# The low parts of V move from GpSimd to VectorE, and V's cut on ScalarE moves ahead of the gelu

## The chip, the cores and the metric

The kernel runs on one core of a Trainium2 chip. A core has five engines, each with a queue of its own that it works off in order: TensorE (PE; its weight loads are listed apart as PEld), VectorE (DVE), ScalarE (ACT), GpSimd (POOL) and SyncE (SP), which here only issues transfers. Engines wait for each other by semaphores alone. The metric is the device time of one execution in microseconds, as a median of several runs.

## The reference

One layer of a hybrid decoder, for 528 prompt tokens (16 of them meta tokens) and 8 sample tokens: RWKV-7 time mixing beside differential attention, merged by gates, and behind them a mixer of small experts (PEER). The change lies in this last part:

```
    q = (x @ lp['peer_wq']).reshape(N, PEER_HEADS, 2, PEER_DHALF)
    ...
    def block(args):
        xb, ib, gb = args
        hid = jnp.einsum('td,thkd->thk', xb, u_tab[ib]).astype(F32)
        hid = jax.nn.gelu(hid, approximate=False) * gb
        return jnp.einsum('thk,thkd->td', hid.astype(xb.dtype), v_tab[ib])
```

There are 128x128 = 16384 experts, each a row of 1024 numbers in the table U and one in V. A token takes 8 heads times 16 experts.

## The kernel before

For 392 of the 520 tokens that are put out the kernel does not gather: `peer_experts` goes through all experts densely, as 64 pairs of blocks of 128 experts, and a matrix M of gates, zero nearly everywhere, picks the few that count. For a pair, U is turned by transposes (`turn`, into PSUM tile pU), multiplied with the tokens (`product_u`, into pH), sent through gelu, multiplied with M (`gate`, giving G), and multiplied with V (`product_v`, eight products n = 0 to 7 into four tiles pV); the function `add` then adds each pV to the accumulator (tile keep_xT). The other 128 tokens are done by gathering: GpSimd fetches rows of U and later of V by indirect transfers (`gather`), 128 of each table, into ten buffers, and VectorE uses each (`use_row`).

Products run in a rounded format (fp32r) with three terms, so every operand is split in two. The high part is a copy by ScalarE (UH by `cut_u`, VH by `cut_v`, GH by `cut_g`); the low part is the operand less its high part (UL by `rest_u` on VectorE from PSUM, GL by `rest_g` and VL by `rest_v` on GpSimd).

The order is written out by hand, for each engine, in bodies. Body m works on three pairs at once: p = Pair(m) is in `product_v` and `add`, q = Pair(m+1) in `product_u`, gelu, gating and the cuts of G and V, and r = Pair(m+2) in `turn`, `cut_u` and `rest_u`, and its loads are issued. Twenty of the pairs are `early`: their hidden values were worked out in a stage before and are loaded from memory, so they have neither `turn` nor `product_u`. This makes three kinds of bodies, called so from here on:

- A: q is early. There is no `product_u`, but r's turns. Bodies 3, 6, ..., 60.
- B: neither q nor r is early. Bodies 0, 1, 4, 7, ..., 61.
- C: r is early. There is `product_u`, but no turns. Bodies 2, 5, ..., 59.

So they come as A, B, C, A, B, C. TensorE's order in a body is `product_u` of q (48 products), then the eight `product_v` of p (6 products each), with one of r's four turns ahead of every second of them. VectorE's order is the two gatings of q, and then r's `rest_u` and p's `add` in TensorE's order, with the rows to use spread among the adds: in B and C five to seven rows, in A one or two, in body 32 (a C) none. Rows 0 to 127 are of U, the first half of the stage, and the others of V, the second half. GpSimd's order in a body is VL of q, the two GL of q, and then as many gathers as VectorE uses rows.

What waits for what, where the change touches it: a turn waits until VectorE has made UL from the pU tile that it writes, so the third turn waits for the first `rest_u` of the same body; `gate` waits for gelu; the second half's gelu stands on ScalarE behind the cut of G's first half, which waits for the first `gate`; `product_v` waits for VL and GL of its pair, which were made one body earlier; the load of V into a buffer waits for the VL made from it; `cut_v` waits for the landing of V and for all eight `product_v` of the pair two before.

Of the kernel before, what the change touches and what calls it, by code (L numbers as in the profile page):

```python
# [13 lines left out]
F32 = mybir.dt.float32  # L14
# [3 lines left out]
ALU = mybir.AluOpType  # L18
# [99 lines left out]
def sc(nc):  # L118
    return nc.scalar.activation
# [2194 lines left out]
def peer_experts(nc, ins, c, xh, xl, mscr, mlast, acc, xs, ys, rows_of, gate_of, spare, hscr):  # L2314


    NQ = KEYS // 2
# [8 lines left out]
    with Stage(nc, "experts") as s:  # L2326
        U = [s.sb(f"U{b}", [P, 2, D]) for b in range(2)]
        V = [s.sb(f"V{b}", [P, 2, D]) for b in range(2)]
# [3 lines left out]
        VH = [s.sb(f"VH{b}", [P, 2, D], F32R) for b in range(2)]  # L2332
        VL = [s.sb(f"VL{b}", [P, 2, D], F32R) for b in range(2)]
# [12 lines left out]
        turned, u_hi, u_lo, hidden, gelued, gated, g_hi, g_lo, v_hi, v_lo, summed, added = (  # L2346
            s.sem(n) for n in ("turned", "u_hi", "u_lo", "hidden", "gelued", "gated", "g_hi", "g_lo", "v_hi", "v_lo",
                               "summed", "added"))
# [44 lines left out]
        def schedule(eng, first, body, tail, between=None):  # L2393

            first()
            for m in range(2):
                body(Pair(m), Pair(m + 1), Pair(m + 2))
            for lo, hi in ((0, 5), (5, 10)):
                with eng.Fori(lo, hi) as i:
                    for off in range(2, 2 + PERIOD):  # L2400
                        body(Pair(off, i), Pair(off + 1, i), Pair(off + 2, i))
                if lo == 0 and between:
                    between()
            tail()

        def share(n):

            return 0 if n == TURN else 1 if Pair(n + 1).early else 5

        def until(n):  # L2410

            lo, hi, k = (0, TURN, 0) if n <= TURN else (TURN + 1, NB, K)
            return k + sum(share(m) for m in range(lo, n)) * K // sum(share(m) for m in range(lo, hi))
# [22 lines left out]
        @blk.sync  # L2436
        def _(sp):
            schedule(sp, lambda: (load(sp, Pair(0)), load(sp, Pair(1))), lambda p, q, r: load(sp, r), lambda: None)
# [59 lines left out]
        def cut_u(act, q, st):  # L2498
            e, a = st // 2, st % 2
            act.wait_ge(turned, q.ucount(4, st + 1))  # L2500
            if q.uafter(1):
                act.wait_ge(hidden, q.ucount(2, e - 1))
            sc(nc)(UH[e][:, 4 * a:4 * a + 4, :], pU[a][:, :, :], ACT.Copy).then_inc(u_hi, 1)  # L2503

        def cut_v(act, q):
            act.wait_ge(v_in[q.b], q.loads())
            if q.after(2):
                act.wait_ge(summed, q.count(ND, -ND))
            sc(nc)(VH[q.b][:, :, :], V[q.b][:, :, :], ACT.Copy).then_inc(v_hi, 1)  # L2509

        def gelu(act, q, e):

            if q.early:
                act.wait_ge(u_in[q.b], q.loads())
                act.wait_ge(gated, q.count(2, e - 1))
                sc(nc)(pH[e][:, 0:DT], U[q.b][:, e, 0:DT], ACT.Gelu).then_inc(gelued, 1)
            else:
                act.wait_ge(hidden, q.ucount(2, e + 1))
                sc(nc)(pH[e][:, 0:DT], pH[e][:, 0:DT], ACT.Gelu).then_inc(gelued, 1)  # L2519

        def cut_g(act, q, e):
            act.wait_ge(gated, q.count(2, e + 1))
            if q.after(2):
                act.wait_ge(summed, q.count(ND, -ND))
            sc(nc)(GH[q.b][:, e, :], G[e][:, :], ACT.Copy).then_inc(g_hi, 1)  # L2525

        @blk.scalar
        def _(act):
            def hidden_values(q):
                gelu(act, q, 0)  # L2530
                cut_v(act, q)
                cut_g(act, q, 0)
                gelu(act, q, 1)

            def first():
                for st in range(4):
                    cut_u(act, Pair(0), st)
                hidden_values(Pair(0))
                cut_g(act, Pair(0), 1)
                for st in range(4):  # L2540
                    cut_u(act, Pair(1), st)

            def body(p, q, r):
                hidden_values(q)
                if not r.early:
                    cut_u(act, r, 0)
                cut_g(act, q, 1)
                if not r.early:
                    for st in range(1, 4):
                        cut_u(act, r, st)  # L2550

            def between():
                act.wait_ge(spent, K)
                sc(nc)(hid[:, :], hid[:, :], ACT.Gelu).then_inc(own, 1)

            def tail():
                hidden_values(Pair(NQ - 1))
                cut_g(act, Pair(NQ - 1), 1)

            schedule(act, first, body, tail, between)  # L2560


        def rest_g(pool, q, e):
            pool.wait_ge(g_hi, q.count(2, e + 1))
            nc.gpsimd.tensor_tensor(GL[q.b][:, e, :], G[e][:, :], GH[q.b][:, e, :].bitcast(F32), ALU.subtract).then_inc(g_lo, 1)  # L2565

        def rest_v(pool, q):
            pool.wait_ge(v_hi, q.count(1, 1))
            nc.gpsimd.tensor_tensor(VL[q.b][:, :, :], V[q.b][:, :, :], VH[q.b][:, :, :].bitcast(F32), ALU.subtract).then_inc(v_lo, 1)  # L2569

        def gather(pool, n):
            table = ins["peer_u"] if n < K else ins["peer_v"]
            if n >= SLOTS:
# [4 lines left out]
        @blk.gpsimd  # L2578
        def _(pool):
            def all_of(q):  # L2580
                rest_v(pool, q)
                rest_g(pool, q, 0)
                rest_g(pool, q, 1)

            for n in range(SLOTS):
                gather(pool, n)
            all_of(Pair(0))
            for m in range(NB):
                all_of(Pair(m + 1))
                for n in range(until(m) + SLOTS, min(2 * K, until(m + 1) + SLOTS)):  # L2590
                    gather(pool, n)
            all_of(Pair(NQ - 1))


        def rest_u(dve, q, st):
            e, a = st // 2, st % 2
            dve.wait_ge(u_hi, q.ucount(4, st + 1))
            nc.vector.tensor_tensor(UL[e][:, 4 * a:4 * a + 4, :], pU[a][:, :, :], UH[e][:, 4 * a:4 * a + 4, :].bitcast(F32),  # L2598
                                    ALU.subtract).then_inc(u_lo, 1)

        def gate(dve, q, e):
            dve.wait_ge(m_in[q.b], q.loads(2))
# [9 lines left out]
        def use_row(dve, n):  # L2612

            dve.wait_ge(landed[n % SLOTS], 16 * (n // SLOTS + 1))
            if n < K:
                nc.vector.scalar_tensor_tensor(out=row[n % SLOTS], in0=row[n % SLOTS], scalar=1.0, in1=xs[:, :],
                                               op0=ALU.mult, op1=ALU.mult, accum_out=hid[:, n:n + 1]).then_inc(spent, 1)
            else:
                if n == K:
                    dve.wait_ge(own, 1)  # L2620
                    nc.vector.tensor_tensor(hid[:, :], hid[:, :], gate_of[:, :], ALU.mult).then_inc(own, 1)
                    dve.wait_ge(own, 2)
                else:
                    dve.wait_ge(spent, n)
                nc.vector.scalar_tensor_tensor(out=ys[:, :], in0=row[n % SLOTS], scalar=hid[:, n - K:n - K + 1], in1=ys[:, :],
                                               op0=ALU.mult, op1=ALU.add).then_inc(spent, 1)

        @blk.vector
        def _(dve):
            dve.sem_inc(added, 4)  # L2630
            nc.vector.memset(ys[:, :], 0.0)
            for st in range(4):
                rest_u(dve, Pair(0), st)
            for e in range(2):
                gate(dve, Pair(0), e)
            for st in range(4):
                rest_u(dve, Pair(1), st)
            for m in range(NB):
                p, q, r = Pair(m), Pair(m + 1), Pair(m + 2)
                mine = list(range(until(m), until(m + 1)))  # L2640
                for e in range(2):
                    gate(dve, q, e)
                for n in range(ND):
                    if n % 2 == 0 and not r.early:
                        rest_u(dve, r, n // 2)
                    add(dve, p, n)
                    for one in mine[n * len(mine) // ND:(n + 1) * len(mine) // ND]:
                        use_row(dve, one)
            for e in range(2):
                gate(dve, Pair(NQ - 1), e)  # L2650
            for p in (NQ - 2, NQ - 1):
                for n in range(ND):
                    add(dve, Pair(p), n)
# [151 lines left out]
```

## Time and profile before

| what | value |
|---|---|
| median of 3 runs | 2651.5 us (2651.25 to 2652.78) |
| the profiled execution | 2648.13 us, its span 2646.7 us |
| mean granted TensorE clock | 0.929 |
| busy share of the span | PE 89%, PEld 78%, DVE 64%, ACT 29%, POOL 34% |
| the stage of `peer_experts` | from about 1556 to 2630 us of the span |

Times in the profile are microseconds from the span's start. A row of the timeline gives the start, the length, the engine, the line, the operation, what it writes and reads, how many it merges, and in brackets the idle time of its engine before it with what ended it ("issue" where nothing in the profile shows it). A row of the waits gives who waited, for whom, the sum in us, the number of times and the longest. A row of the windows gives the stretch and its length, then busy time and number of instructions of PE, PEld, DVE, ACT and POOL, the granted TensorE clock as a share of the full 2.4 GHz, the busy share of the DMA engines and GB/s.

### The profile page before, as it was taken

The page shows a single profiled execution, that of the slowest core. Times are in us where ns is not written, and L with a number is a line of the kernel's source. Part 1 is how long each engine was busy: PE and PEld are TensorE (multiplying, and loading weights), DVE is VectorE, ACT ScalarE, POOL GpSimd, SP SyncE. Part 2 cuts the span into 40 slices and gives each one's busy share as a digit, 9 for nine tenths or more (in the row PEclk, how much of TensorE's full clock was granted, in tenths as well). Part 3 has the DMA queues.
Part 4 walks back from the last instruction along what each step waited for, and adds up shares of the span by engine and source line. Part 5 has one row for each costly group of instructions (what it writes and reads, how often), then busy time and mean ns, then how long its engine had stood idle before and what let it go on. Part 6 is the DMA issues. An engine that isn't in the chain of part 4 may idle for free. (4 is left out here: it accounts for less than half of the span.)

```text
span 2646.7 us, 44935 instructions
## 1 busy us (share of the span) xinstructions
PE 2354.4 (89%) x16971; PEld 2073.1 (78%) x16971; DVE 1700.3 (64%) x3598; ACT 772.8 (29%) x1303; POOL 910.8 (34%) x651
## 2 busy tenths in 40 slices
PE   2999888888869896999989979999999999999988
PEld 2899777766543596776668759999999999989988
DVE  2662555444567342899669726777776668777775
ACT  1422111122322221112257733333333332323331
POOL 2000000000014000223200036777777767777772
PEclk8999988988568898999989989999999999999999
DMA  2223000211248321222317987777787777787871
GB/s 69 72 85 115 13 3 3 64 49 60 62 142 298 113 85 50 59 79 88 114 53 198 225 315 259 277 256 274 272 270 262 263 260 269 262 298 254 285 244 68
DMA packets 252158, 428.95 MB, mean 162 GB/s; under 512 B 81030, under 2 KB 181825, under 8 KB 237282
## 3 DMA queue, kind: packets, MB, share of 16 engines
q1 hardware_dynamic: 206433, 264.20, 31.3%
q0 software_dynamic: 45568, 162.63, 18.0%
q8 instruction: 103, 1.69, 0.3%
q14 instruction: 54, 0.43, 0.1%
HBM read 383.10 MB, written 43.68 MB: 161 GB/s over the span
## 5 line engine op out<-in xcount | busy, mean ns | idle before, releaser
L2469 PE MATMUL experts_pV<-experts_GH,experts_VH 128*128 128x392 f32 x1024 | 370.0, 361 | 0.7 <-DVE keep_xT L2610 0.7
L2469 PE MATMUL experts_pV<-experts_GH,experts_VL 128*128 128x392 f32 x1024 | 353.3, 345 | 0.0
L2469 PE MATMUL experts_pV<-experts_GL,experts_VH 128*128 128x392 f32 x1024 | 353.0, 345 | 0.0
L2569 POOL TENSOR_TENSOR experts_VL<-experts_V,experts_VH 128x2048 fp32r<-128x2048 f32 x64 | 295.3, 4614 | 116.7 <-ACT experts_VH L2509 116.4
L2610 DVE TENSOR_TENSOR keep_xT<-experts_pV,keep_xT 128x392 f32<-128x392 f32 x512 | 276.7, 555 | 39.9 <-PE experts_pV L2469 39.8
L2458 PE MATMUL experts_pH<-keep_xh,experts_UH 128*128 128x392 f32 x704 | 241.4, 343 | 0.0
L2458 PE MATMUL experts_pH<-keep_xl,experts_UH 128*128 128x392 f32 x704 | 240.0, 341 | 0.0
L2458 PE MATMUL experts_pH<-keep_xh,experts_UL 128*128 128x392 f32 x704 | 239.5, 340 | 0.0
L2606 DVE TENSOR_TENSOR experts_G<-experts_pH,experts_M 128x392 f32<-128x392 f32 x128 | 72.0, 563 | 250.6 <-ACT experts_pH L2519 134.9
L1260 POOL IOTA att_dist<- 128x528 f32 x1 | 0.6, 572 | 633.4 <-POOLq L73 633.4
L2469 PEld LDWEIGHTS experts_pV<-experts_GH,experts_VH 128*128 128x128 f32 x1024 | 196.2, 192 | 5.9 <-DVE keep_xT L2610 4.0
L2469 PEld LDWEIGHTS experts_pV<-experts_GL,experts_VH 128*128 128x128 f32 x1024 | 196.7, 192 | 0.0
L2469 PEld LDWEIGHTS experts_pV<-experts_GH,experts_VL 128*128 128x128 f32 x1024 | 196.3, 192 | 0.0
L2565 POOL TENSOR_TENSOR experts_GL<-experts_G,experts_GH 128x392 fp32r<-128x392 f32 x128 | 175.3, 1393 | 2.8 <-ACT experts_GH L2525 2.8
L2509 ACT ACTIVATE experts_VH<-experts_V 128x2048 fp32r<-128x2048 f32 x64 | 122.4, 1912 | 130.7 <-PE experts_pV L2469 130.7
L2503 ACT ACTIVATE experts_UH<-experts_pU 128x512 fp32r<-128x512 f32 x176 | 104.5, 595 | 186.5 <-PE experts_pU L2448 186.5
L2448 PE MATMUL experts_pU<-keep_ident,experts_U 128*128 128x128 f32 x704 | 110.0, 281 | 53.4 <-DVE experts_UL L2598 45.5
L2448 PEld LDWEIGHTS experts_pU<-keep_ident,experts_U 128*128 128x128 f32 x704 | 88.8, 144 | 66.9 <-DVE experts_UL L2598 52.5
L2519 ACT ACTIVATE experts_pH<-experts_pH 128x392 f32<-128x392 f32 x88 | 42.4, 482 | 314.1 <-PE experts_pH L2458 314.1
L2458 PEld LDWEIGHTS experts_pH<-keep_xh,experts_UL 128*128 128x128 f32 x704 | 132.6, 188 | 0.0
L2458 PEld LDWEIGHTS experts_pH<-keep_xl,experts_UH 128*128 128x128 f32 x704 | 132.4, 188 | 0.0
L2458 PEld LDWEIGHTS experts_pH<-keep_xh,experts_UH 128*128 128x128 f32 x704 | 132.4, 188 | 0.0
(432 smaller groups left out, 5330.8 us busy)
## 6 DMA issues: line engine op xcount, KB each, us to landing
experts_V<-in_peer_v SPq DMA_DIRECT2D x64, 1024.0 KB, 6.7
experts_U<-in_peer_u SPq DMA_DIRECT2D x44, 1024.0 KB, 8.4
scratch_gates<-spread_M SPq DMA_DIRECT2D x3, 7680.0 KB, 35.6
experts_M<-scratch_gates SPq DMA_DIRECT2D x64, 360.0 KB, 3.1
keep_K<-in_cache_k SPq DMA_DIRECT2D x64, 256.0 KB, 3.5
keep_V<-in_cache_v POOLq DMA_DIRECT2D x64, 256.0 KB, 3.9
front_w<-in_w_in SPq DMA_DIRECT2D x30, 512.0 KB, 3.9
pick_U<-in_peer_u SPq DMA_DIRECT2D x24, 512.0 KB, 4.2
```

What stands on the lines that cost most here:

```text
L1260: nc.gpsimd.iota(dist[:, :], pattern=[[-1, WM]], base=META + 3 * P, channel_multiplier=1, allow_small_or_imprecise_dtypes=True).then_inc(b ...
L2448: last = nc.tensor.transpose(pU[a][:, k, :], U[q.b][:, e, (4 * a + k) * P:(4 * a + k + 1) * P], c["ident"][:, :])
L2458: last = nc.tensor.matmul(pH[e][:, 0:DT], u[e][:, k, :], x[:, k, :], start=(k == 0 and n == 0), stop=(k == KD - 1 and n == 2))
L2469: last = nc.tensor.matmul(pV[n % 4][:, 0:DT], l, r, start=(t == 0), stop=(t == 5))
L2503: sc(nc)(UH[e][:, 4 * a:4 * a + 4, :], pU[a][:, :, :], ACT.Copy).then_inc(u_hi, 1)
L2509: sc(nc)(VH[q.b][:, :, :], V[q.b][:, :, :], ACT.Copy).then_inc(v_hi, 1)
L2519: sc(nc)(pH[e][:, 0:DT], pH[e][:, 0:DT], ACT.Gelu).then_inc(gelued, 1)
L2565: nc.gpsimd.tensor_tensor(GL[q.b][:, e, :], G[e][:, :], GH[q.b][:, e, :].bitcast(F32), ALU.subtract).then_inc(g_lo, 1)
L2569: nc.gpsimd.tensor_tensor(VL[q.b][:, :, :], V[q.b][:, :, :], VH[q.b][:, :, :].bitcast(F32), ALU.subtract).then_inc(v_lo, 1)
L2606: nc.vector.tensor_tensor(G[e][:, :], pH[e][:, 0:DT], M[q.b][:, e, :], ALU.mult).then_inc(gated, 1)
L2610: nc.vector.tensor_tensor(acc[:, n, 0:DT], pV[n % 4][:, 0:DT], acc[:, n, 0:DT], ALU.add).then_inc(added, 1)
```

## The change

`rest_v`, the subtraction that makes VL, is taken out of GpSimd's queue and put into VectorE's, ahead of the first `gate` of its pair. On ScalarE `cut_v`, which makes VH, comes ahead of the first gelu of its pair and no longer behind it. Semaphores and their counts stay as they are.

```diff
             def hidden_values(q):
+                cut_v(act, q)
                 gelu(act, q, 0)
-                cut_v(act, q)
                 cut_g(act, q, 0)
                 gelu(act, q, 1)
...
-        def rest_v(pool, q):
-            pool.wait_ge(v_hi, q.count(1, 1))
-            nc.gpsimd.tensor_tensor(VL[q.b][:, :, :], V[q.b][:, :, :], VH[q.b][:, :, :].bitcast(F32), ALU.subtract).then_inc(v_lo, 1)
-
...
             def all_of(q):
-                rest_v(pool, q)
                 rest_g(pool, q, 0)
                 rest_g(pool, q, 1)
...
+        def rest_v(dve, q):
+            dve.wait_ge(v_hi, q.count(1, 1))
+            nc.vector.tensor_tensor(VL[q.b][:, :, :], V[q.b][:, :, :], VH[q.b][:, :, :].bitcast(F32), ALU.subtract).then_inc(v_lo, 1)
...
+            rest_v(dve, Pair(0))
             for e in range(2):
                 gate(dve, Pair(0), e)
...
                 mine = list(range(until(m), until(m + 1)))
+                rest_v(dve, q)
                 for e in range(2):
                     gate(dve, q, e)
...
+            rest_v(dve, Pair(NQ - 1))
             for e in range(2):
                 gate(dve, Pair(NQ - 1), e)
```

VectorE at the end of body 5 (a C) and the start of body 6 (an A), before the change. The gating is experts_G, `rest_u` is experts_UL, `add` is keep_xT, `use_row` is the one that writes experts_hid; line numbers are those of the kernel before.

```order
L2616 SCALAR_TENSOR_TENSOR experts_row,experts_hid<-experts_row,keep_xs 128x1024
L2610 TENSOR_TENSOR keep_xT<-experts_pV,keep_xT 128x392
L2616 SCALAR_TENSOR_TENSOR experts_row,experts_hid<-experts_row,keep_xs 128x1024
L2606 TENSOR_TENSOR experts_G<-experts_pH,experts_M 128x392 x2
L2598 TENSOR_TENSOR experts_UL<-experts_pU,experts_UH 128x512
L2610 TENSOR_TENSOR keep_xT<-experts_pV,keep_xT 128x392 x2
L2598 TENSOR_TENSOR experts_UL<-experts_pU,experts_UH 128x512
```

The same place of VectorE's queue after the change; line numbers are those of the changed kernel, and experts_VL is `rest_v`.

```order
L2615 SCALAR_TENSOR_TENSOR experts_row,experts_hid<-experts_row,keep_xs 128x1024
L2609 TENSOR_TENSOR keep_xT<-experts_pV,keep_xT 128x392
L2615 SCALAR_TENSOR_TENSOR experts_row,experts_hid<-experts_row,keep_xs 128x1024
L2598 TENSOR_TENSOR experts_VL<-experts_V,experts_VH 128x2048
L2605 TENSOR_TENSOR experts_G<-experts_pH,experts_M 128x392 x2
L2593 TENSOR_TENSOR experts_UL<-experts_pU,experts_UH 128x512
L2609 TENSOR_TENSOR keep_xT<-experts_pV,keep_xT 128x392 x2
L2593 TENSOR_TENSOR experts_UL<-experts_pU,experts_UH 128x512
```

One instruction of 128x2048 now stands between the last row of the C body and the gating of the A body; the rest is as it was.

ScalarE in body 3 (an A), the change against the kernel before. The gelu of an early pair reads experts_U and writes experts_pH, `cut_v` writes experts_VH, `cut_g` experts_GH; REGISTER_ALU rows work out the count that a wait needs.

```order
-L2514 REGISTER_ALU
-L2516 ACTIVATE experts_pH<-experts_U 128x392
-L2508 REGISTER_ALU
-L2509 ACTIVATE experts_VH<-experts_V 128x2048
+L2506 REGISTER_ALU
+L2508 REGISTER_ALU
+L2509 ACTIVATE experts_VH<-experts_V 128x2048
+L2516 ACTIVATE experts_pH<-experts_U 128x392
 L2522 REGISTER_ALU
 L2525 ACTIVATE experts_GH<-experts_G 128x392
```

The cut of V and the first gelu have changed places; the cut of G's first half stays behind both.

## Rows read from the trace of the kernel before

**Rows 1.** Waits of TensorE's weight loads, first half of the stage, 1590 to 2130.
```profile
PEld experts_pU L2448 <- DVE experts_UL L2598: 18.8, 10, 2.6
```
**Rows 2.** Waits of TensorE's weight loads, second half, 2130 to 2620.
```profile
PEld experts_pU L2448 <- DVE experts_UL L2598: 30.2, 9, 7.6
PEld experts_pV L2469 <- DVE keep_xT L2610: 4.0, 15, 0.7
```
**Rows 3.** Windows, cut at first product_v weight loads: C, A, A, A, A, C, A, A.
```profile
1670.56:1679.59 9.03, 9.03 (x53) 8.99 (x53) 7.59 (x13) 1.47 (x4) 8.59 (x5) 1.00 0.60 180
1679.59:1700.01 20.42, 19.17 (x114) 18.67 (x113) 12.60 (x24) 8.35 (x12) 14.21 (x9) 1.00 0.83 295
...
1775.29:1798.27 22.98, 20.75 (x114) 20.19 (x113) 13.68 (x26) 8.35 (x12) 15.83 (x10) 0.93 0.82 286
1969.27:1990.67 21.40, 19.16 (x115) 18.67 (x114) 14.68 (x26) 8.35 (x12) 15.89 (x10) 1.00 0.88 308
2114.22:2133.14 18.92, 18.92 (x115) 18.78 (x114) 9.97 (x18) 8.18 (x12) 9.63 (x5) 1.00 0.53 183
2202.72:2212.05 9.33, 9.33 (x54) 8.99 (x53) 7.89 (x10) 1.70 (x4) 8.88 (x5) 1.00 0.70 217
2212.05:2235.51 23.46, 20.93 (x112) 20.14 (x112) 18.46 (x23) 8.11 (x12) 16.27 (x11) 0.93 0.85 299
2567.15:2595.10 27.95, 20.65 (x112) 19.99 (x112) 19.07 (x22) 8.18 (x12) 12.09 (x7) 0.88 0.46 162
```
**Rows 4.** Timeline of VectorE, second half: C from 2202.72, A from 2212.05.
```profile
2203.67 0.57 DVE L2606 TENSOR_TENSOR experts_G<-experts_pH,experts_M 128x392 f32<-128x392 f32 x1 [3.60 <-issue]
...
2205.72 2.16 DVE L2625 SCALAR_TENSOR_TENSOR keep_ys<-experts_row,experts_hid,keep_ys 128x1024 f32<-128x1024 f32 x1
...
2208.27 1.58 DVE L2625 SCALAR_TENSOR_TENSOR keep_ys<-experts_row,experts_hid,keep_ys 128x1024 f32<-128x1024 f32 x1
...
2215.73 1.27 DVE L2625 SCALAR_TENSOR_TENSOR keep_ys<-keep_xn,experts_hid,keep_ys 128x1024 f32<-128x1024 f32 x1
2216.93 0.55 DVE L2606 TENSOR_TENSOR experts_G<-experts_pH,experts_M 128x392 f32<-128x392 f32 x1
2218.52 0.57 DVE L2606 TENSOR_TENSOR experts_G<-experts_pH,experts_M 128x392 f32<-128x392 f32 x1 [1.04 <-issue]
2219.00 0.68 DVE L2598 TENSOR_TENSOR experts_UL<-experts_pU,experts_UH 128x512 fp32r<-128x512 f32 x1
```
**Rows 5.** Timeline of TensorE's weight loads, the same A body.
```profile
2219.73 0.31 PEld L2448 LDWEIGHTS experts_pU<-keep_ident,experts_U 128*128 128x128 f32 x3 [2.86 <-DVE experts_UL L2598]
```
**Rows 6.** Lines of use_row: shortest, median and longest in ns, first and last start.
```profile
L2616 DVE SCALAR_TENSOR_TENSOR experts_row<-experts_row,keep_xs x76: 1204/1208/2973, 1595.5 to 2100.5; 128x1024 f32<-128x1024 f32 x76
L2625 DVE SCALAR_TENSOR_TENSOR keep_ys<-experts_row,experts_hid,keep_ys x76: 1265/1271/6047, 2125.2 to 2610.3; 128x1024 f32<-128x1024 f32 x76
```
**Rows 7.** Timeline of VectorE, first half, the C body from 1670.56.
```profile
1675.68 2.07 DVE L2616 SCALAR_TENSOR_TENSOR keep_xn<-keep_xn,keep_xs 128x1024 f32<-128x1024 f32 x1
```
**Rows 8.** Timeline of GpSimd, the stretch of rows 4.
```profile
2201.18 4.62 POOL L2569 TENSOR_TENSOR experts_VL<-experts_V,experts_VH 128x2048 fp32r<-128x2048 f32 x1 [0.37 <-ACT experts_VH L2509]
2205.76 3.01 POOL L2565 TENSOR_TENSOR experts_GL<-experts_G,experts_GH 128x392 fp32r<-128x392 f32 x2
...
2214.78 1.37 POOL L2575 DMA_INDIRECT keep_xn<-in_peer_v,keep_rows_of  x1 [0.31 <-issue]
```
**Rows 9.** Groups of VectorE by form: busy us, mean ns of one, idle before.
```profile
L556 DVE TENSOR_TENSOR front_wl<-front_w,front_wh 128x1024 fp32r<-128x1024 f32 x30 | 36.8, 1225 | 67.2 <-ACT front_wh L511 66.7
L1552 DVE TENSOR_TENSOR keep_K<-keep_K,dec_Q 128x4096 f32<-128x4096 f32 x8 | 35.4, 4425 | 11.6 <-DMA keep_K<-in_cache_k 11.1 <-issue 0.3
```
**Rows 10.** Timeline of VectorE, the last row before the A at 2567.15 gates.
```profile
2570.83 6.05 DVE L2625 SCALAR_TENSOR_TENSOR keep_ys<-experts_row,experts_hid,keep_ys 128x1024 f32<-128x1024 f32 x1
```
**Rows 11.** Timeline of VectorE, the first gating of a B body.
```profile
1696.15 0.57 DVE L2606 TENSOR_TENSOR experts_G<-experts_pH,experts_M 128x392 f32<-128x392 f32 x1 [3.15 <-issue]
```
**Rows 12.** Timeline of ScalarE, the cut of V in the A body from 2212.05.
```profile
2211.75 1.92 ACT L2509 ACTIVATE experts_VH<-experts_V 128x2048 fp32r<-128x2048 f32 x1 [6.56 <-PE experts_pV L2469]
```

## The prediction, made before the changed kernel ran

> **What bounds the kernel now.** The change touches the last large stage alone, from 1556 to 2630 us of the span, where 64 pairs of expert blocks are worked off. So I first read who waits for whom in it, TensorE's weight loads first, since they are TensorE's own order of work. In the first half of the stage they idle 18.8 us in 10 places [rows 1], in the second 30.2 us in 9 places, and 4.0 us more in small waits for the adds [rows 2]. Every one of these waits is for VectorE: the transposes `turn` of U wait for a low part UL. No row names GpSimd or ScalarE.
>
> Then I cut the stage at the first `product_v` weight load of each body, and took the windows [rows 3]. The reader is to see that only A bodies lose time. The A at 2114.22, between the halves, has no rows to use and takes 18.92 us, with TensorE busy throughout. A bodies of the first half take 20.42 us (most) or 21.40 and 22.98, those of the second 23.46 (most). C bodies take 9.03 to 9.33, near the 9.03 of full work.
>
> Third, VectorE's timeline from a C body into the A behind it [rows 4]. Its queue is in order and it comes late. In C TensorE needs only 9 us, while VectorE has 8 adds and 5 or 6 rows of `use_row`. At 2216.93, 4.9 us into A, VectorE gets to the first gating; the second follows 1.04 us after the first's end, since ScalarE's cut of G and its gelu lie between; the first UL starts at 2219.00 and ends about 2219.7. That is when TensorE resumes, after 2.86 us of waiting [rows 5]. **So a microsecond put ahead of the gating in A is a microsecond of TensorE**, and so is one taken away.
>
> Fourth, why VectorE is late. A `use_row` takes 1.21 us in the first half and 1.27 in the second when nothing disturbs it (medians in [rows 6]). In C the first ones take 2.16 and 1.58 [rows 4], or 2.07 in the first half [rows 7], while GpSimd runs the low parts of V (4.62 us) and of G (3.01 us for two) [rows 8]. Such stretching is in C and hardly elsewhere on the path.
>
> **The change, part by part.** *Removed from GpSimd:* 64 low parts of V at about 4.62 us each [rows 8]. Nothing on TensorE waits for them [rows 1, 2]: a pair's low part is used one body later. What the removal gives is the relief of VectorE's rows in C. Second half: (2.16-1.27)+(1.58-1.27)=1.20 us. The low part of G's second half still runs there. It follows the second gating, which ends at 2204.24, by a cut of about 0.5 us, and takes about 1.0, so until about 2205.85; the first row starts at 2205.72 [rows 4]. I take off 0.15: relief 1.05. First half: 2.07-1.21=0.86, less 0.15: 0.7. One row before the A at 2567.15 takes 6.05 us [rows 10], 4.78 too much, and is freed as well.
>
> *Added on VectorE:* 64 subtractions of 128x2048, both inputs in SBUF, output fp32r. No row has this size. The same form at 1024 takes 1.225 us, and 4096 take 4.425 [rows 9], so 2048 take 1.225+1024*(4.425-1.225)/3072=2.29 us; the next instruction starts 0.07 us before the shown end (2215.73+1.27 against 2216.93), so 2.22 on the queue. Bounds: 1.15 if it ran at double rate, which neither row shows, and 2.29 and one hold by GpSimd (about 1.0) above. I take 2.22.
>
> The Trainium skill, GPSIMD Engine Reference, section 4.1 Engine selection, says that elementwise work on two inputs belongs on VectorE, GpSimd being about half as fast. The rows agree on the ratio (4.62 to an estimated 2.29), and by that rule 64 times 2.3 us, 148 us of engine time, would be saved. That is a gain of the kernel only where GpSimd is waited for, which no row here shows.
>
> Where do the 2.22 us fall? *In B:* VectorE idles 3.15 us before the first gating [rows 11]; they fit, if the high part is ready. Hence ScalarE's part of the change: `cut_v` now starts with the body, beside `product_u`, and is done 1.9 us later [rows 12]. *In C:* the first gating has no idle time before it, but the second waits 3.60 us for `product_u` [rows 4]. A first gating 2.22 us later still leaves 1.4, of which the cut of G takes 0.5. Cost nothing in both; without those waits it would be 2.22 us each. *In A:* there is no `product_u`, and gate 0 starts right at the end of the last row [rows 4]. `cut_v` ends about 1.6 us into the body [rows 12], before VectorE arrives, so it is no wait; gelu, now behind it, is done long before gate 0 too. But nothing hides the 2.22 us: they are **in full on the path, 20 times**. SP's loads of V wait for the low part; it comes no later anywhere but by a few us in A, and the loads are issued a body ahead.
>
> The sum over stalls: 10 A of the first half, 2.22-0.7=+1.5 each: +15. The A at 2114.22: the low part can't start before `cut_v` (1.9), so 1.9+2.22+2.75 (gate 0 to UL's end, as from 2216.93) = 6.9, while TensorE arrives at about 4.8 (2219.73 less the wait of 2.86 [rows 5], from 2212.05): +2. Eight A of the second half, 2.22-1.05=+1.17 each: +9.4. The A at 2567.15: 2.22-1.05-4.78=-3.6. Together +23.
>
> *The clock.* Two A bodies of the same work take 22.98 us at a granted clock of 0.93, and 21.40 at 1.00 [rows 3]: part of the one ran at 1.2 instead of 2.4 GHz, worth about 1.5 us. Of the 12 A bodies with waits over 2.5 us 9 show it, of the 8 with shorter waits none. After the change 19 have waits over 2.5 us. At the same 9 in 12 that is 14 falls instead of 9: +7; bounds 9 (+0) and 19 (+15).
>
> Sum +30 us. The profiled execution took 2648.1 us (span 2646.7), 3.4 under the median of 2651.5; the sum against it is 2678, against the median **2681**.
>
> **Rivals.** *Slower still (0.10):* the new subtraction is itself held by GpSimd in A. It starts as VectorE's last row frees a gather, which takes about 0.9 us alone. At 0.9 us in 20 A bodies, +18: 2699; if the relief in C fails as well (10*0.7+8*1.05=15), 2714. Against it: the row at 2215.73, beside the gather at 2214.78, keeps 1.27 [rows 4, 8], and so does the median row [rows 6], and the low parts of G of that pair come only after gate 0. The Trainium skill, SBUF, section Who interferes with whom, says that a VectorE instruction with two SBUF inputs and a GpSimd instruction that reads SBUF lock each other out, one that only writes does not. By it a gather that reads would hold the subtraction; the 1.27 speaks against that.
>
> *No change (0.05):* the subtraction runs at double rate, 1.15 us. Then the A bodies lose 0.45 and 0.1, the sum of stalls is about +2, and the time 2653. The 1.225 us of the same form at half the size speaks against it.
>
> *Faster (0.06):* the low part costs nothing in A, because UL there waits for something that doesn't hang on VectorE's queue: ScalarE's cut of U, say, behind its gelu. Then only the relief is left, 10*0.7+8*1.05+5.8=21, and some falls of the clock: about 2625. It decides from a cost under the relief, 0.7 to 1.05 us. Against it: UL starts at 2219.00, right behind gate 1, whose wait of 1.04 hangs on gate 0.
>
> **How the numbers follow.** The forecast has 0.79. Its own bounds are +23 (no further falls of the clock) to +38, and +45 if the rows of C gain nothing; a clock that never falls would give +10. The range 2664 to 2699 takes in most of this and the single hold of the slower rival, and leaves out no more than 2 in 10. Within 0.2% (5 us, about what a measurement of this kernel can tell from no change): 0.05. Faster by more: 0.06. Slower by more: 0.89.
>
> **What would show it.** VectorE has 64 instructions of about 2.29 us, GpSimd is about 295 us less busy; rows in C are at 1.2 to 1.3 us; A bodies take about 23 in the first half and 24 to 24.5 in the second, B stays at 18.4, C at 9.0. TensorE's wait for UL rises from 18.8 to about 36 and from 30.2 to about 36. Wrong would be: rows in C still stretched; waits before gating in B or C that have moved onto TensorE; or an A body that starts its gating no later than before.

## The result, and the profile after

The changed kernel takes **2685.5 us** (median of 5 runs, 2683.67 to 2687.12); the kernel before takes 2651.5 on the same chip. The ratio of the two kernels' runs is 1.0138 with a 95% interval of 1.0119 to 1.0157 (the two medians alone give 1.0128): slower by 34 us. The profiled execution took 2686.15 us, its span is 2684.8 (38.1 over that of before), and its mean granted clock is 0.921 instead of 0.929. GpSimd's busy time fell from 910.8 to 598.3 us.

TensorE's weight loads, who waited for whom in the stage, first half and second half (the answer to rows 1 and 2: total us, times, longest):

```profile
PEld experts_pU L2448 <- DVE experts_UL L2593: 34.9, 11, 4.1
...
PEld experts_pU L2448 <- DVE experts_UL L2593: 39.6, 9, 5.0
...
PEld experts_pV L2469 <- DVE keep_xT L2609: 0.5, 1, 0.5
```

In all 75.0 us where before had 18.8+30.2+4.0=53.0 [rows 1, 2]; again VectorE alone is waited for. The windows, cut as in rows 3: C, A, B of the first half, the A without rows ahead, then C and A of the second half, another A, and the last A:

```profile
1671.89:1680.92 9.03, 9.03 (x53) 8.99 (x53) 7.59 (x15) 1.08 (x3) 3.70 (x4) 1.00 0.69 225
1680.92:1704.21 23.29, 20.67 (x115) 20.23 (x114) 16.51 (x24) 8.95 (x13) 7.88 (x7) 0.93 0.71 248
1704.21:1722.63 18.42, 18.42 (x110) 18.31 (x109) 16.41 (x27) 6.18 (x9) 9.07 (x8) 1.00 0.79 279
2140.15:2161.23 21.08, 19.22 (x115) 18.73 (x114) 14.40 (x20) 8.90 (x13) 5.88 (x4) 1.00 0.47 164
2231.53:2240.59 9.06, 9.06 (x53) 9.02 (x53) 7.62 (x11) 1.14 (x3) 4.61 (x5) 1.00 0.79 251
2240.59:2266.33 25.74, 21.77 (x115) 21.28 (x113) 19.02 (x24) 8.88 (x13) 9.60 (x8) 0.87 0.75 265
2293.72:2318.39 24.67, 20.65 (x114) 20.18 (x113) 17.80 (x23) 8.94 (x13) 10.75 (x7) 0.93 0.72 257
2608.68:2633.10 24.42, 20.41 (x114) 19.97 (x113) 17.89 (x23) 8.94 (x13) 4.02 (x4) 0.93 0.47 172
```

B and C are full of TensorE's work, and only the A bodies are longer than this work. Their granted clock is below 1 in 19 of 20; in three (the A at 2240.59 is one) it is 0.87. TensorE is busy for 21.77 us in this one, against 20.65 in the A at 2293.72, at 0.93, and 19.17 in an A of before at 1.00 [rows 3].

VectorE from the end of that C into the A at 2240.59, where rows 4 stood before:

```profile
2234.53 1.28 DVE L2624 SCALAR_TENSOR_TENSOR keep_ys<-experts_row,experts_hid,keep_ys 128x1024 f32<-128x1024 f32 x1
...
2236.20 1.27 DVE L2624 SCALAR_TENSOR_TENSOR keep_ys<-experts_row,experts_hid,keep_ys 128x1024 f32<-128x1024 f32 x1
...
2243.35 1.27 DVE L2624 SCALAR_TENSOR_TENSOR keep_ys<-keep_xn,experts_hid,keep_ys 128x1024 f32<-128x1024 f32 x1
2244.54 2.28 DVE L2598 TENSOR_TENSOR experts_VL<-experts_V,experts_VH 128x2048 fp32r<-128x2048 f32 x1
2246.74 0.55 DVE L2605 TENSOR_TENSOR experts_G<-experts_pH,experts_M 128x392 f32<-128x392 f32 x1
2248.34 0.57 DVE L2605 TENSOR_TENSOR experts_G<-experts_pH,experts_M 128x392 f32<-128x392 f32 x1 [1.04 <-issue]
2248.82 0.68 DVE L2593 TENSOR_TENSOR experts_UL<-experts_pU,experts_UH 128x512 fp32r<-128x512 f32 x1
```

The rows in C are no longer stretched (2.16 and 1.58 before); no row of the stage takes more than 1.30 us. The low part holds the queue for 2.20 us, and the gating starts 6.15 us into the body, where it started at 4.88. TensorE's weight load resumes behind the UL:

```profile
2249.55 0.72 PEld L2448 LDWEIGHTS experts_pU<-keep_ident,experts_U 128*128 128x128 f32 x4 [4.29 <-DVE experts_UL L2593]
```

Its wait was 2.86 [rows 5]. ScalarE is not late: its cut of V ends at 2242.4 and its gelu is done, while GpSimd has a gather beside the low part:

```profile
2240.46 1.92 ACT L2509 ACTIVATE experts_VH<-experts_V 128x2048 fp32r<-128x2048 f32 x1 [6.85 <-PE experts_pV L2469]
2242.28 0.48 ACT L2516 ACTIVATE experts_pH<-experts_U 128x392 f32<-128x392 f32 x1
```
```profile
2243.22 0.94 POOL L2571 DMA_INDIRECT keep_xn<-in_peer_v,keep_rows_of  x1 [0.73 <-DVE keep_ys L2624]
2244.89 2.75 POOL L2571 DMA_INDIRECT keep_xn<-in_peer_v,keep_rows_of  x1 [0.73 <-DVE keep_ys L2624]
```

The low parts as a group (count, busy us, mean ns, idle before):

```profile
L2598 DVE TENSOR_TENSOR experts_VL<-experts_V,experts_VH 128x2048 fp32r<-128x2048 f32 x64 | 146.7, 2292 | 16.7 <-ACT experts_VH L2509 16.7
```

### The profile page after: what moved, and what is told of

Same layout as the page of the kernel before. It is cut to its first block and busy times, and to the rows that moved or that the text cites. A ratio compares the mean times of both kernels' runs of the same rounds, so it can differ in the third digit from the quotient of the medians.

```text
span 2684.8 us, 44935 instructions
## 1 busy us (share of the span) xinstructions
PE 2370.5 (88%) x16971; PEld 2091.2 (78%) x16971; DVE 1798.5 (67%) x3662; ACT 781.5 (29%) x1303; POOL 598.3 (22%) x587
## 5 line engine op out<-in xcount | busy, mean ns | idle before, releaser
L2469 PEld LDWEIGHTS experts_pV<-experts_GH,experts_VH 128*128 128x128 f32 x1024 | 201.7, 197 | 1.0 <-DVE keep_xT L2609 0.5
L2565 POOL TENSOR_TENSOR experts_GL<-experts_G,experts_GH 128x392 fp32r<-128x392 f32 x128 | 132.3, 1034 | 243.7 <-ACT experts_GH L2525 243.7
L2598 DVE TENSOR_TENSOR experts_VL<-experts_V,experts_VH 128x2048 fp32r<-128x2048 f32 x64 | 146.7, 2292 | 16.7 <-ACT experts_VH L2509 16.7
L2593 DVE TENSOR_TENSOR experts_UL<-experts_pU,experts_UH 128x512 fp32r<-128x512 f32 x176 | 120.1, 683 | 19.8 <-ACT experts_UH L2503 19.7
```

Source lines behind the costliest of these rows:

```text
L2469: last = nc.tensor.matmul(pV[n % 4][:, 0:DT], l, r, start=(t == 0), stop=(t == 5))
L2598: nc.vector.tensor_tensor(VL[q.b][:, :, :], V[q.b][:, :, :], VH[q.b][:, :, :].bitcast(F32), ALU.subtract).then_inc(v_lo, 1)
```

## The experiments

Theory: the low part's 2.22 us lie bare on VectorE's in-order queue ahead of the gating in A bodies, and in no other kind; each microsecond there is one of TensorE's, and the clock adds to it. Rivals: the price is paid in B and C as well; or it comes from elsewhere (ScalarE's order, contention).

All times are medians. Each ratio is to runs of the kernel before on the same chip, where its median was 2649.8 to 2651.5 us. "Waits" is the sum of the waits of TensorE's weight loads for the tiles of this stage in the profiled execution (that of e2_move_only took 2729.4 us, the longest of its four runs).

| kernel | us | ratio to before (95%) | waits, us |
|---|---|---|---|
| before | 2651.5 | | 53.0 |
| the change | 2685.5 | 1.0138 (1.0119 to 1.0157) | 75.0 |
| e1_cut_only | 2642.5 | 0.9967 (0.9955 to 0.9978) | 48.2 |
| e2_move_only | 2720.5 | 1.0259 (1.0238 to 1.0280) | 98.4 |
| e3_between_gates | 2649.9 | 0.9998 (0.9986 to 1.0010) | 52.9 |
| e4_a_last | 2615.1 | 0.9862 (0.9841 to 0.9883) | 31.6 |
| e5_more_in_a | 2703.2 | 1.0206 (1.0185 to 1.0226) | 87.1 |
| e6_more_in_b_c | 2683.2 | 1.0127 (1.0108 to 1.0146) | 75.1 |
| e7_rows_to_a | 2648.1 | 0.9992 (0.9982 to 1.0001) | 51.0 |
| e8_last_rows_to_a | 2612.7 | 0.9863 (0.9845 to 0.9881) | 33.6 |
| e9_before_rows | 2685.4 | 1.0130 (1.0111 to 1.0148) | 77.4 |
| e10_gelu_first_in_a | 2595.3 | 0.9793 (0.9775 to 0.9811) | 17.1 |
| e11_gelu_first_rows_late | 2594.3 | 0.9785 (0.9764 to 0.9806) | 14.8 |
| e12_before_rows_late | 2642.9 | 0.9970 (0.9960 to 0.9980) | 54.8 |

### The two parts apart

ScalarE's part alone, on the kernel before:

```diff
             def hidden_values(q):
+                cut_v(act, q)
                 gelu(act, q, 0)
-                cut_v(act, q)
                 cut_g(act, q, 0)
```

> ScalarE's part alone: V's cut stands ahead of the gelu, the low part of V stays GpSimd's. Theory (the loss comes from VectorE's 2.22 us ahead of the gating in A bodies, and ScalarE's order costs nothing): no loss; GpSimd gets the cut earlier, so that its work is over somewhat earlier in C and VectorE's first row there is held less, by 0.4 to 0.7 us; 2636 to 2653 us, A bodies at most as long as before. Rival (ScalarE's order carries a part of the 34 us): above 2656 us, with A bodies longer than before.

It took 2642.5, a little faster than before. VectorE in the first two rows of a C of the first half, and in the first row of one of the second half:

```profile
1669.77 1.29 DVE L2616 SCALAR_TENSOR_TENSOR keep_xn<-keep_xn,keep_xs 128x1024 f32<-128x1024 f32 x1
...
1671.94 1.21 DVE L2616 SCALAR_TENSOR_TENSOR keep_xn<-keep_xn,keep_xs 128x1024 f32<-128x1024 f32 x1
...
2197.59 2.31 DVE L2625 SCALAR_TENSOR_TENSOR keep_ys<-experts_row,experts_hid,keep_ys 128x1024 f32<-128x1024 f32 x1
```

and an A of the first half in the windows:

```profile
1675.82:1695.42 19.60, 19.17 (x114) 18.68 (x113) 11.78 (x22) 8.95 (x13) 15.14 (x9) 1.00 0.80 293
```

With the cut earlier, GpSimd's VL is over before the rows of the first half start, and its second GL ends 0.2 us into the first of them. These two rows took 1.22 and 2.07 before (the second is that of [rows 7]) and take 1.29 and 1.21 here, and the A body 19.60 instead of 20.42. That is the relief by itself, 0.8 us. In the second half the first row is still stretched, and the A body from 2203.77 takes 23.45 us, as before.

VectorE's part alone, with the cut of V behind the gelu as before:

```diff
             def hidden_values(q):
-                cut_v(act, q)
                 gelu(act, q, 0)
+                cut_v(act, q)
                 cut_g(act, q, 0)
```

> VectorE's part alone: the low part of V is made by VectorE ahead of the gating, V's cut stays behind the gelu on ScalarE. Theory: in B and C VectorE then waits for the cut, the first gating comes only 1.9 + 2.2 us after the gelu, the second about 1.4 us later than now, and what is left of it when the rows of C begin, 0.9 us or more, lengthens each A body: 2700 to 2715 us, so ScalarE's part is a needed half of the change. Rival (the order on ScalarE is of no weight): 2683 to 2688 us, as the changed kernel.

2720.5, somewhat over what was expected. VectorE ahead of the first gating of a B body:

```profile
1712.91 2.29 DVE L2598 TENSOR_TENSOR experts_VL<-experts_V,experts_VH 128x2048 fp32r<-128x2048 f32 x1 [4.91 <-ACT experts_VH L2509]
1715.12 0.56 DVE L2605 TENSOR_TENSOR experts_G<-experts_pH,experts_M 128x392 f32<-128x392 f32 x1
1716.72 0.57 DVE L2605 TENSOR_TENSOR experts_G<-experts_pH,experts_M 128x392 f32<-128x392 f32 x1 [1.04 <-issue]
```

The cut now waits for `product_u` through the gelu, VectorE idles 4.91 us for it, and the late gating of B and C is carried along the queue into A: an A and a C of the second half are

```profile
2213.36:2239.82 26.46, 21.71 (x114) 21.00 (x113) 18.04 (x23) 7.64 (x10) 8.29 (x7) 0.87 0.72 244
...
2258.24:2267.65 9.41, 9.41 (x55) 9.00 (x54) 8.37 (x12) 2.14 (x5) 4.21 (x5) 1.00 0.69 230
```

So ScalarE's part is worth 8 to 9 us alone and 35 us (2720.5-2685.5) once the low part stands on VectorE.

### The place in A

The low part of an A body between its two gatings (B and C as in the change):

```diff
-                rest_v(dve, q)
-                for e in range(2):
-                    gate(dve, q, e)
+                if not q.early:
+                    rest_v(dve, q)
+                gate(dve, q, 0)
+                if q.early:
+                    rest_v(dve, q)
+                gate(dve, q, 1)
```

> The changed kernel, but in A bodies the low part of V stands between the two gatings, where VectorE idles 1.04 us. Theory: the second gating starts 0.48 + 2.22 = 2.70 us after the first instead of 2.22 + 1.59 = 3.81, so TensorE waits 1.1 us less in each of 20 A bodies (-22 us), and in the first half, where the waits come down to about 2.0 us, the clock's falls go too (up to -10): 2652 to 2665 us. Rival (the place within A is of no weight, VectorE's total work or GpSimd's hold counts): within 3 us of 2685.

2649.9, 2 us under the range that was expected, and the same as before. VectorE in an A of the second half:

```profile
2222.56 0.56 DVE L2605 TENSOR_TENSOR experts_G<-experts_pH,experts_M 128x392 f32<-128x392 f32 x1
2223.03 2.28 DVE L2598 TENSOR_TENSOR experts_VL<-experts_V,experts_VH 128x2048 fp32r<-128x2048 f32 x1
2225.23 0.56 DVE L2605 TENSOR_TENSOR experts_G<-experts_pH,experts_M 128x392 f32<-128x392 f32 x1
```

The second gating no longer idles for 1.04 us; the low part has used that gap, and half of its price is gone.

The low part of an A body at the end of the body:

```diff
-                rest_v(dve, q)
+                if not q.early:
+                    rest_v(dve, q)
                 for e in range(2):
                     gate(dve, q, e)
                 for n in range(ND):
...
                         use_row(dve, one)
+                if q.early:
+                    rest_v(dve, q)
```

> The changed kernel, but in A bodies the low part of V stands at the body's end, behind the last row, while B and C keep it ahead of the gating. Theory: the 2.22 us leave TensorE's path in all 20 A bodies, the relief of the rows in C stays: waits of about 0.8 us in the first half and 1.7 us in the second, no falls of the clock: 2608 to 2625 us, faster than before and after. Rival (VectorE's added 147 us of work cost time wherever they stand): 2650 us or more.

2615.1, as expected, 70 us under the change. An A of each half:

```profile
1679.60:1699.22 19.62, 19.19 (x115) 18.69 (x113) 16.09 (x24) 8.95 (x13) 7.90 (x7) 1.00 0.71 256
2200.53:2221.52 20.99, 19.22 (x115) 18.73 (x113) 18.51 (x24) 8.88 (x13) 9.35 (x8) 1.00 0.80 281
```

The clock stays at 1.00 in 17 of the 20 A bodies. Only the place in VectorE's queue differs from the change: the price was the place.

### A known amount more

A further 128x512 subtraction, whose output nothing reads, ahead of the low part, in A bodies (e5_more_in_a, shown) or in the others (`if not q.early`, e6_more_in_b_c):

```diff
+                if q.early:
+                    dve.wait_ge(v_hi, q.count(1, 1))
...
+                    nc.vector.tensor_tensor(fill[:, :], V[q.b][:, 1, 0:512], VH[q.b][:, 1, 0:512].bitcast(F32), ALU.subtract).then_inc(filled, 1)
                 rest_v(dve, q)
```

> The changed kernel, and in A bodies one more VectorE instruction ahead of the low part of V: a subtraction of 128x512 into a tile of its own that nobody reads (about 0.69 us shown, 0.62 on the queue). Theory: every A body gets longer by 0.62 us, 20 times, +12, and up to +8 more where the clock falls a second time: 2696 to 2707 us. Rival (the 34 us come from the rows or the locks, not from the queue ahead of the gating in A): within 4 us of 2685.

> The changed kernel, and the same unread subtraction of 128x512 ahead of the low part of V in B and C bodies instead, twice as many places. Theory: the waits before the gatings there still hold it (the second gating of C idles 1.8 us or more, of which 1.04 is its own chain): no change, 2681 to 2690 us. Rival (VectorE's work costs time wherever it is added, since VectorE is near full): 42 times 0.62 us, 2705 us or more.

Both came as expected. In A the waits rise by 12.1 us (0.6 for each of 20) and the time by 17.7; with the same in 42 B and C bodies the waits stay at 75.1 and the time does not rise (2683.2). That rules out the rival that B and C pay.

### Other rows ahead of A

The change with five or six rows in A and B and one or two in C:

```diff
-            return 0 if n == TURN else 1 if Pair(n + 1).early else 5
+            return 0 if n == TURN else 1 if Pair(n + 2).early else 5
```

> The changed kernel with its rows to use dealt out otherwise: five or six in A and B bodies, one or two in C, instead of five or six in B and C. Theory (VectorE is late in A because of C's rows): VectorE comes to A early, and the low part of V there waits for V's cut as in the A without rows, which takes 21.08 us: 20 A bodies of about 21.1 instead of 24.1 on average, no falls of the clock, -60 us: 2618 to 2635 us. Rival (the added subtraction alone makes the A bodies long, whatever the rows): above 2660 us.

2648.1: a gain of 37 us on the change, but too little. VectorE at the start of the A body from 1684.07, and TensorE's resumption:

```profile
1685.95 2.29 DVE L2598 TENSOR_TENSOR experts_VL<-experts_V,experts_VH 128x2048 fp32r<-128x2048 f32 x1 [0.31 <-ACT experts_VH L2509]
```
```profile
1690.98 0.42 PEld L2448 LDWEIGHTS experts_pU<-keep_ident,experts_U 128*128 128x128 f32 x4 [2.26 <-DVE experts_UL L2593]
```

VectorE is now in time and waits for the cut of V, 1.92 us that starts with the body. Cut, low part, gatings and UL make 1.9+2.2+2.75=6.9 us, and TensorE resumes 6.9 us into the body. The expectation had this second chain, from the A without rows ahead (21.08 us), and it came in all 20 A bodies as a wait of 2.2 to 2.3 us. What it had wrong are two things behind it. It allowed for no fall of the clock, and 11 of these bodies fell. And the rows, now among A's adds, bring further waits of 0.2 to 0.7 us. Two A bodies, one with a fall and one with such waits:

```profile
1732.84:1755.52 22.68, 20.76 (x114) 20.21 (x113) 19.64 (x30) 8.88 (x13) 10.56 (x9) 0.92 0.71 248
1782.92:1804.78 21.86, 19.64 (x115) 18.61 (x114) 20.51 (x32) 8.28 (x11) 9.91 (x9) 1.00 0.75 274
```

The same shift of rows on e4_a_last:

> Both: rows dealt out as five or six in A and B and one or two in C, and the low part of V at the end of A bodies. Theory: all A bodies come down to the 19.3 us of the one without rows in the kernel with the low part last in A, so 20 times 19.32 = 386 us instead of 414 there: 2585 to 2597 us. Rival (the rows, now in A, delay its later low parts of U, or B's gating): 2605 us or more.

2612.7, no gain on e4_a_last. The A bodies together fall from 413.6 to 398.9 us, but the B bodies rise from 405.1 to 415.2: in the second half TensorE now waits there for late adds and UL, and most B bodies take 19.3 us instead of 18.4. So the rival of the expectation, that the rows delay B, holds in part. In A something else is left, too. ScalarE, and VectorE's first gating, in the A from 1676.04:

```profile
1675.97 1.92 ACT L2509 ACTIVATE experts_VH<-experts_V 128x2048 fp32r<-128x2048 f32 x1 [6.69 <-PE experts_pV L2469]
1677.79 0.48 ACT L2516 ACTIVATE experts_pH<-experts_U 128x392 f32<-128x392 f32 x1
```
```profile
1678.36 0.57 DVE L2605 TENSOR_TENSOR experts_G<-experts_pH,experts_M 128x392 f32<-128x392 f32 x1 [0.75 <-issue]
```

The first gating starts just behind the gelu, and this stands behind the cut of V, whose result A no longer needs early. So ScalarE's order is turned back in A alone:

```diff
-                cut_v(act, q)
+                if not q.early:
+                    cut_v(act, q)
                 gelu(act, q, 0)
+                if q.early:
+                    cut_v(act, q)
```

> As e8_last_rows_to_a, and in A bodies alone ScalarE's gelu comes ahead of the cut of V again. In the trace of e8 the first gating in A waits for the gelu behind the 1.92 us cut. If that wait is what is left, the first stall of A (0.6 to 0.7 us between weight loads, 0.18 of it work) goes in 20 bodies, and the two behind it (0.4, 0.84) shrink: 2612.7 less 9 to 20 is 2593 to 2604. If the later two come from the rows between the adds and not from the late start, they stay, and the time is 2602 to 2606; no gain at all would mean that something else holds UL there.

2595.3, as expected for this being the wait: the A bodies together take 384.1 us, and the B bodies stay at 414.5. With the rows of A behind the adds 2 to 7:

> As e10_gelu_first_in_a, and in A bodies the rows come behind the adds n = 2 to 7 (one each) and no longer from n = 1 on. If the rows between the early adds cause what is left in A of e8 (waits of 0.4 and 0.84), A comes to 18.9 to 19.2 us and the time to 2588 to 2597. If the late rows push rest_v, now last in A, and the gating of B behind it onto TensorE, B rises above 18.4 and the time is 2600 to 2615.

2594.3: within what was expected, but no different from e10_gelu_first_in_a. A is at 18.87 (first half) and 19.38 us, and B of the second half stays at the 19.30 of the two kernels before it:

```profile
1672.59:1691.46 18.87, 18.87 (x115) 18.72 (x114) 17.83 (x29) 7.90 (x10) 9.53 (x8) 1.00 0.67 217
...
2205.21:2224.51 19.30, 18.96 (x108) 18.14 (x109) 18.26 (x22) 6.05 (x9) 11.16 (x9) 1.00 0.96 358
```

### Is VectorE the better place at all?

The kernel before, low parts on GpSimd, with the rows of e7_rows_to_a, and then with those of e11_gelu_first_rows_late:

> The kernel before with the share of rows decided by r's earliness in place of q's: five or six rows in A and B, one or two in C; VL stays on GpSimd. If the lateness that VectorE brings from C is the whole loss, A starts its gating near the start of the body, and the time falls to 2600 to 2625 us, a little of it given back because the rows in A now lie beside GpSimd's VL and GL there and are stretched to 1.6 to 2.1 us. If the rows in A only delay rest_u and the adds there by as much as they no longer delay the gating, 2640 to 2655.

> As e9_before_rows, with the rows in A behind the adds n = 2 to 7 as in e11. It tells what the low part of V on VectorE is worth once VectorE brings no lateness into A: if the stretching by GpSimd's VL is worth anything on the path, this kernel stays 5 to 20 us behind e11_gelu_first_rows_late (2600 to 2615 us); if GpSimd's VL hides as well as VectorE's, both are at 2588 to 2600.

Both missed, and tell most: 2685.4 and 2642.9, that is 90 and 49 us behind e10_gelu_first_in_a and e11_gelu_first_rows_late, which have the same rows with the low part on VectorE (and V's cut ahead of the gelu in B and C, the part that gave 8 to 9 us in e1_cut_only). VectorE, GpSimd and TensorE's resumption in the A from 1681.34 of e9_before_rows:

```profile
1684.92 0.68 DVE L2598 TENSOR_TENSOR experts_UL<-experts_pU,experts_UH 128x512 fp32r<-128x512 f32 x1
1685.52 1.03 DVE L2610 TENSOR_TENSOR keep_xT<-experts_pV,keep_xT 128x392 f32<-128x392 f32 x2
1686.46 5.35 DVE L2616 SCALAR_TENSOR_TENSOR keep_xn<-keep_xn,keep_xs 128x1024 f32<-128x1024 f32 x1
```
```profile
1684.16 4.64 POOL L2569 TENSOR_TENSOR experts_VL<-experts_V,experts_VH 128x2048 fp32r<-128x2048 f32 x1
1688.75 1.97 POOL L2565 TENSOR_TENSOR experts_GL<-experts_G,experts_GH 128x392 fp32r<-128x392 f32 x2
```
```profile
1692.47 0.72 PEld L2448 LDWEIGHTS experts_pU<-keep_ident,experts_U 128*128 128x128 f32 x4 [3.90 <-DVE experts_UL L2598]
```

UL and the adds, one input of which is in PSUM, take their usual 0.68 and 0.5 us beside VL. The row, both inputs in SBUF, takes 5.35 instead of 1.21 and ends 1.1 us after the last of GpSimd's three subtractions; the next UL stands behind it on VectorE's queue, and TensorE waits for that. The expectation had put it at 1.6 to 2.1, from rows that had met only the end of GpSimd's work; the 6.05 of rows 10 was the nearer row. The Trainium skill, SBUF — State Buffer, section Who interferes with whom, says that a VectorE instruction with two SBUF inputs contends for an exclusive lock with a GpSimd instruction that reads SBUF, and that one with at most one SBUF input, outside the two-port modes, does not. These rows agree: 5.35 us against the usual 0.68 and 0.5.

In e12_before_rows_late a row stands one UL later and still takes 4.31 us, and TensorE's waits are mostly for the adds behind it (37.3 us of 54.8):

```profile
1780.48 4.31 DVE L2616 SCALAR_TENSOR_TENSOR experts_row<-experts_row,keep_xs 128x1024 f32<-128x1024 f32 x1
```

So VectorE is the better place with these orders of rows. No run tries the low part at another place of GpSimd's queue.

## Why the prediction was right

*The bound* held: all of TensorE's waits in the stage are for VectorE, in A bodies; e5_more_in_a against e6_more_in_b_c shows that a microsecond ahead of A's gating costs one, and in B and C none.

*The price* held: 64 low parts of 2.292 us, 2.20 on the queue (2246.74-2244.54), against 2.29 and 2.22.

*The relief* held: 0.8 us in the first half by e1_cut_only (predicted 0.7); and by the change itself, where TensorE's wait in such an A rose by 1.37 us for 2.20 on the queue. This is the wait in the A at 1679.59 of before, and in the A at 1680.92 of after:

```profile
1685.82 0.42 PEld L2448 LDWEIGHTS experts_pU<-keep_ident,experts_U 128*128 128x128 f32 x4 [1.58 <-DVE experts_UL L2598]
```
```profile
1688.52 0.63 PEld L2448 LDWEIGHTS experts_pU<-keep_ident,experts_U 128*128 128x128 f32 x4 [2.95 <-DVE experts_UL L2593]
```

In the second half, gating in A is later by 6.15-4.88=1.27 us, against +1.17 predicted. The row of 6.05 us is gone.

*Hidden in B and C* held: in the trace after, the B and the C shown stay at 18.42 and 9.03, no body of either kind shows a wait, and e2_move_only shows that this rests on ScalarE's part.

*The A without rows:* 18.92 to 21.08 us, +2.2 against +2. It does have one row, unlike what the prediction says, but behind its gating and adds (at 2125.22 before), so that the argument stands. e7_rows_to_a shows the same chain in all A bodies.

*The stalls* were +23 in the sum and are 75.0-53.0=+22.0: in the first half 34.9-18.8=16.1 (predicted 15+2), in the second 39.6+0.5-30.2-4.0=5.9 (predicted 9.4-3.6=5.8).

*The clock is the term that was mis-sized:* predicted 14 falls instead of 9, +7 us, at most +15. All 19 A bodies with long waits fell, and in three the fall was twice as long, which before happened in one. Ten more falls at about 1.5 us (20.67-19.17) and two more long ones at 1.1 (21.77-20.65) make 17 us. The lengths say the same: the A bodies grew by 482.4-442.4=40.0 us and the waits in them by 75.0-51.6=23.4 (another 1.4 of the waits before lay in C), so 16.6 is left for the clock. The C bodies gave 2.1 back, the 1.4 of waits among them. 40.0-2.1=37.9 is nearly all of the 38.1 us of the span.

So on the two profiled executions the sum was 8 us short: 30 against 38, with the clock 9.6 too low and the stalls 1 too high. The medians differ by 34 only because the profiled execution of before lay 3.4 us under its median and the one after 0.6 over. That the forecast of 2681 came within 5 us of 2685.5 is in part luck. That the stalls came out right is not.

The 9 in 12 of before was read as a chance, but the 19 waits after were longer (2.89 to 5.05 us) than all but one of those (2.5 to 2.87, and one of 7.6), and every one had its fall. Which waits let the clock fall is not settled: in e7_rows_to_a it fell in 11 A bodies and stayed in nine, all with a wait of 2.2 to 2.3 us, and in e4_a_last it fell in two of eight A bodies with a wait of 2.1.

*The rivals:* the low part is not held by gathers (all 64 take 2.28 to 2.35 us; it is the gather beside one that takes longer), it does not run at double rate, and it is not free in A. The Trainium skill, GPSIMD Engine Reference, section 4.1 Engine selection, puts elementwise work on VectorE and has GpSimd about half as fast on two inputs; the runs agree, 4.62 us became 2.29. With another place in the queue the move gains 1.4% (e4_a_last) to 2.1% (e11_gelu_first_rows_late with its other edits). The place alone decided the sign here.

## What to carry to other kernels

When work moves to an engine with an in-order queue, ask for each kind of loop body what that queue idles for at the new place; a move that is free in two bodies of three can lose in the third, and the same instruction at the end of that body can turn the loss into a gain. Shortening one chain shows the next: after VectorE's lateness came the cut of V, then the gelu behind it, each readable as the idle time ahead of the instruction that had been late. Count TensorE's waits at more than their length: between the kernels of the table with the most and the fewest, 98.4-14.8=83.6 us of waits went with 2729.4-2593.6=135.8 us of their profiled executions, 1.6 us for each.

## What the runs showed of the hardware

The granted clock of a body, a mean over stretches at 2.4 and at 1.2 GHz, fell to 0.87 where waits were long, with TensorE busy for 21.77 us on work that takes 19.17 at 1.00; before only one A body, at 0.88 with a wait of 7.6 us, had that [rows 2, 3].

A row on VectorE beside GpSimd's subtractions took 5.35 us instead of 1.21, while gatings, UL and adds beside them kept their length.

In the other direction a gather on GpSimd is held by rows as well as by low parts, and what counts is which began first. The gather at 2214.78 [rows 8] began 0.72 us into this row of before and ended 0.82 us after it:

```profile
2214.06 1.27 DVE L2625 SCALAR_TENSOR_TENSOR keep_ys<-keep_xn,experts_hid,keep_ys 128x1024 f32<-128x1024 f32 x1
```

From 1590 us on, 89 gathers of before that began inside a row and 43 of after that began inside a low part all ended 0.8 us after that instruction did, the one at 2244.89 among them. The gathers that began ahead of a row kept 0.94 us, and so did 19 that began in the first 0.07 us of a row or low part. The low parts kept their length, all 64 at 2.28 to 2.35 us.
